# Side steps handed out behind every second weight tile instead of behind each one

## What was changed

`interleave` still adds `per` to the account `due` behind each item of the main generator, but hands out side steps only behind every second item (the first, the third, and so on), all that are due by then. At `per` 1.0 that is two steps at a time, at 1.5 three, at 1.4 two or three. The work of each step, the tiles and the total number of steps stay as they are; all six calls of `interleave` are affected, and `fill` is not.

```diff
 def interleave(main, side, per=1.0):
+
     due = 0.0
-    for _ in main:
+    for n, _ in enumerate(main):
         due += per
+        if n % 2:
+            continue
         while due >= 1:
             next(side, None)
             due -= 1
     for _ in side:
         pass
```

## The computation

```python
def first_block(x, ...):
    h = rmsnorm(x, g_mix_pre)
    mix = hybrid_mixer(h, w_in, w_out, ...)      # h @ w_in (2048x5920), NSA, MoBA, forgetting and dilated attention, @ w_out
    x = x + rmsnorm(mix, g_mix_post)
    h2 = rmsnorm(x, g_mlp_pre)
    y = square(relu(h2 @ w_up)) @ w_down         # 2048x8192, 8192x2048
    return x + rmsnorm(y, g_mlp_post)

def even_layer(x, ...):                          # @ w_in, chunked relative attention (8 heads), mLSTM (4 heads), @ w_out
def odd_layer(x, ...):                           # @ w_in, convolution and RG-LRU, gated delta rule, @ w_out
```

## Where the time went without the edit

| what | value |
|---|---|
| median of 3 runs | 2273.57 us (2272.13 to 2276.6) |
| the profiled execution, its own time | 2271.45 us |
| its span | 2270.1 us |
| busy: TensorE, VectorE, ScalarE, GpSimd | 2173.5, 1268.1, 1106.6, 158.8 us |
| mean DMA rate over the span | 173 GB/s |

### One profiled run, no edit

One profiled execution on the slowest core, in us unless ns is written; L12 is line 12 of the kernel. 1 busy time (PEld: TensorE's weight loads), 2 busy tenths in 40 slices (PEclk: granted clock), 3 DMA queues, 4 the chain that ended last, 5 costly groups with the idle time before them and its releaser, 6 DMA issues.

```text
span 2270.1 us, 28971 instructions
## 1 busy us (share of the span) xinstructions
PE 2173.5 (96%) x11637; PEld 1847.5 (81%) x11637; DVE 1268.1 (56%) x1823; ACT 1106.6 (49%) x1780; POOL 158.8 (7%) x154
## 2 busy tenths in 40 slices
PE   8999989989999999999998999999999999988889
PEld 6788878868888888888887888879988888877877
DVE  5454555565545555555566444655566557766555
ACT  6453445554444444444445445644455556675423
POOL 1001020010000000000001000000002000001231
PEclk9999999989999999999999999999999999999999
DMA  6645545445555555565655655644547645544225
GB/s 226 202 142 156 157 136 185 173 142 189 187 191 191 187 189 192 188 188 191 203 196 176 195 189 182 205 139 150 157 168 240 222 150 149 170 141 147 68 80 195
DMA packets 202470, 393.53 MB, mean 173 GB/s; under 512 B 12753, under 2 KB 51929, under 8 KB 200928
## 3 DMA queue, kind: packets, MB, share of 16 engines
q1 hardware_dynamic: 195072, 361.73, 49.7%
q0 software_dynamic: 7264, 29.95, 3.8%
HBM read 383.17 MB, written 8.45 MB: 173 GB/s over the span
## 4 chain that ended last, share of the span: by engine, by line
PE 87%; DVE 6%; ACT 4%; issue 2%; DMA 1%; POOL 0%; SPq 0%; DVEq 0%; ACTq 0%
PE gemm L1131 26%; PE gemm L1133 26%; PE gemm L1132 25%; PE bank L1114 4%; DVE w_lo L2052 2%; ACT w_hi L1647 1%; PE bank L1209 1%; ACT arena L1948 1%; PE bank L1524 1%; ACT arena L1686 0%; DMA w_raw<-in_ev_w_out 0%; DVE arena L2059 0%; PE bank L1514 0%; PE bank L1236 0%; PE bank L1235 0%
## 5 line engine op out<-in xcount | busy, mean ns | idle before, releaser
L2052 DVE TENSOR_TENSOR w_lo<-w_raw,w_hi 128x1024 fp32r<-128x1024 f32 (+5 forms) x712 | 874.3, 1233 | 724.6 <-ACT w_hi L1647 723.0
L1647 ACT ACTIVATE w_hi<-w_raw 128x1024 fp32r<-128x1024 f32 (+5 forms) x712 | 726.3, 1025 | 656.9 <-PE gemm L1133 612.8
L1131 PE MATMUL gemm<-w_hi,xA_hi 128*128 128x512 f32 (+6 forms) x1952 | 763.9, 391 | 9.7 <-DVE w_lo L2052 9.7
L1133 PE MATMUL gemm<-w_hi,xA_lo 128*128 128x512 f32 (+6 forms) x1952 | 745.3, 382 | 0.0
L1132 PE MATMUL gemm<-w_lo,xA_hi 128*128 128x512 f32 (+6 forms) x1952 | 744.9, 382 | 0.0
L1131 PEld LDWEIGHTS gemm<-w_hi,xA_hi 128*128 128x128 f32 x1952 | 371.9, 191 | 69.8 <-DVE w_lo L2052 11.9
L1133 PEld LDWEIGHTS gemm<-w_hi,xA_lo 128*128 128x128 f32 x1952 | 370.9, 190 | 60.8
L1132 PEld LDWEIGHTS gemm<-w_lo,xA_hi 128*128 128x128 f32 x1952 | 372.2, 191 | 55.8
L1131 PE MATMUL gemm<-w_hi,xB_hi 128*128 128x512 f32 x896 | 355.0, 396 | 0.0
L1133 PE MATMUL gemm<-w_hi,xB_lo 128*128 128x512 f32 x896 | 350.1, 391 | 0.0
L1132 PE MATMUL gemm<-w_lo,xB_hi 128*128 128x512 f32 x896 | 349.5, 390 | 0.0
(11 more groups left out here) (336 smaller groups left out, 1239.0 us busy)
## 6 DMA issues: line engine op xcount, KB each, us to landing
w_raw<-in_w_up SPq DMA_DIRECT2D x128, 512.0 KB, 3.6
w_raw<-in_w_down SPq DMA_DIRECT2D x128, 512.0 KB, 3.7
w_raw<-in_ev_w_in SPq DMA_DIRECT2D x112, 512.0 KB, 3.3
w_raw<-in_w_in SPq DMA_DIRECT2D x64, 512.0 KB, 3.8
w_raw<-in_od_w_in SPq DMA_DIRECT2D x64, 458.0 KB, 3.7
w_raw<-in_w_out SPq DMA_DIRECT2D x32, 512.0 KB, 3.7
w_raw<-in_ev_w_out SPq DMA_DIRECT2D x32, 512.0 KB, 4.2
w_raw<-in_od_w_in SPq DMA_DIRECT2D x32, 512.0 KB, 4.2
```

Source lines behind the costliest of these rows:

```text
L1131: pe.matmul(out, xh, hi, start=(k0 + j == 0), stop=False)
L1133: t = pe.matmul(out, xl, hi, start=False, stop=(k0 + j == nk - 1))
L1647: act.activation(k.w_hi[:, j % SPLIT_SLOTS, 0:GRAN * w], piece, ACT.Copy).then_inc(s["w_hi_made"], 1)
L2052: dve.tensor_tensor(k.w_lo[:, slot, cols], k.raw[:, j % RAW_SLOTS, cols], k.w_hi[:, slot, cols].bitcast(F32), ALU.subtract).then_inc(s["w_ ...
```

## Forecast, written ahead of the run

TensorE was taken to bound the stretches changed, busy 96% of the span. 43 newly bare links of 0.7 us make 30 us, less a third covered 20 us; 2273.6 + 20 gives about 2293 us, range 2275 to 2316 us.

## Measured

| | before | after |
|---|---|---|
| median | 2272.85 us (2270.77 to 2276.6) | 2306.23 us (2304.42 to 2306.88) |
| span of the profiled execution | 2270.1 us | 2304.3 us |
| TensorE busy | 2173.5 us | 2186.6 us |
| mean granted clock of TensorE | 0.983 | 0.977 |

The account below looks back on a forecast made before the run.

Parts of the forecast that it names:

- The price of one bare link: Attention steps: copy of p between two TensorE steps of one visit costs 0.7 us, about 0.2 handover plus 0.5 copying.
- The further 1.08 us of a w_hi conversion: Attention steps: TensorE stands 1.08 us more where ScalarE's copy of p comes behind a w_hi conversion.
- Which links are bare: Side chains' ScalarE or VectorE links without a product between neighbouring TensorE steps; 43 counted at 0.7 us, 30 us.
- 12 links: Relative attention, pace 1.0: half of neighbouring steps now touch, so 12 of 24 links become bare, 0.7 us each.
- 4 links: mLSTM, pace 1.0: half of neighbouring steps now touch, so 4 of 8 links become bare, 0.7 us each.
- A third taken as covered: All bare links: other TensorE work of the visit and ScalarE's tile of lead cover a third, leaving 20 of 30 us.
- 27 links of 0.7 us: Mixers, pace 1.5: 40 attention items with two links each; touching neighbours go from 1 to 2 of 3, baring some 27.
- The odd layer: Odd layer's interleaving: chains leave two empty slots before TensorE needs them, so nothing is added.
- The way named for a time no slower than before: Odd stretch and first mixer: TensorE's steps first, waiting chains halve, ending near 2268 us; chances faster 0.12, within 0.2% 0.13.
- chains with both ends in a visit: Mixers, every fourth tile: 67 chains at 0.76 us cost 51 us, compression some 20 us; about 2345 us.
- neighbouring pairs: Mixers, every fourth tile: 49 pairs at 0.7 us cost 34 us, wherever fed, compression 11 us; about 2319 us.

## Review

### Why the prediction was right, and where its sum was off

The main cause of the 33 us: the side steps of the four attention mixers (steps of attention and the like, put between the products of the weight tiles) now come three at a time behind every second weight tile. TensorE meets in one visit both the instruction that feeds VectorE or ScalarE and the one that needs their answer, with no product in between. With the change made in the mixers' interleaving alone the kernel took 2303.38 us against 2274.91, +28.5 us. In the full change the mixers took 414.5 us instead of 382.8; TensorE stood idle 18.8 us longer there and was busy 12.9 us longer, at a granted clock of 0.95 instead of 0.98.

- **Direction and range: right.** Slower was forecast, 2293 us with 2275 to 2316; it was 2306. No work was added, TensorE is what bounds these stretches, and what it waits for there is not won back. That the forecast of +20 us came within 14 us is partly luck: as below, it held too much for the even layer and nothing for the compression and the clock.
- **The price of one bare link: right in sum.** 0.7 us was forecast for ScalarE's copy of p (the softmax numerators) between two TensorE steps of one visit. TensorE's waits for this copy came to 4.0 us in 6 times, 0.67 us each. Its parts were misread: the copy started 0.2 us after the transposes in the kernel before because ScalarE was still at a conversion of weights to w_hi, until 129.67 us. In the kernel after the copy starts 0.04 us behind the transposes, takes 0.49 us, and TensorE goes on 0.14 us later. The further 1.08 us of a w_hi conversion did not show in any of the six waits.
- **Which links are bare: wrong in what counts as one.** The prediction stated the condition "both TensorE steps in one visit" but counted every pair of neighbouring steps, such as the copy and the multiplication. A pair costs little if the transposes that feed the copy came two tiles earlier. With two steps at a time and the other parity, which puts all 24 such pairs of the relative attention side by side, TensorE waited 5 times for them, and the stage took 161.7 us instead of 154.3: +7.4 us and not 24 times 0.7, or 17. With the change's own parity this stage cost 0.2 us where 12 links had been counted. The mLSTM did cost 4.8 us, where 4 links, 2.8 us, had been counted.
- **A third taken as covered, and the mixers' size.** For the mixers' attention the sum held 27 links of 0.7 us, less a third: 13 us. With only the attention's steps held back the kernel took 18.2 us more; in its trace the mixers took 20.2 us more, 12.4 us of idle time and 7.9 us of longer busy time. The order of work holds 26 new neighbours, but also 24 new chains with both ends in one visit: 13 through the copy, and 11 through bank 2, which every multiplication by p writes and VectorE must first have read. That second kind was not in the prediction; TensorE waited 7.6 us for it in the full change, against 4.2 us before. Nor is this count the whole of it: the 24 chains brought 11 more waits, 6.7 us in the full change, and one neighbouring pair (exponent, then transposes) cost 2.3 us.
- **Left out: the compression.** The prediction priced attention items only. The first mixer's key and value compression is a single serial chain in which nearly each step feeds the next. Held back alone, the compression cost 11.4 us, over a third of the result; the prediction gave 20 us to everything.
- **Left out: the clock.** Over a third of the mixers' cost is not waiting but longer matmul time, and the clock accounts for most of that. In the compression the granted clock fell from 0.95 to 0.87 and TensorE's busy time rose from 65.2 to 70.0 us. In one visit of it the clock fell to half while TensorE ran matmuls of 15 columns, as it had in the kernel before; there a product followed and it was back after 3.4 us, here a wait of 1.68 us followed and it stayed down for 10.2 us. The Trainium skill, in "TensorE: Matmul & The Clock Gate", section "What's actually happening", says that the throttled clock is the default and activity releases it. The trace agrees: the mixers spent 17 us at the half clock before and 38 us with the longer visits.
- **The odd layer: nearly right.** Nothing was forecast; it took 1.7 us less. The way named for a time no slower than before (TensorE's steps first in each visit, chains that shorten) did come about in the relative attention as to the order, but the chains did not shorten: 3.2 us idle against 3.1, and the stage +0.2 us.

What stays open: how the cost of a longer visit grows. With six steps at a time in the mixers the kernel took 2332.67 us against 2271.91, between what chains with both ends in a visit (2345) and neighbouring pairs (2319) would give. Why less than half of the new chains made TensorE wait is open too. Nor was the split between waiting and clock tested by itself; it is read from the traces.

### What to carry to other kernels

Where filler work on the bounding engine hides the round trips of side chains, count for each change of order how many round trips lose all their filler: both the feeding and the consuming instruction of the bounding engine in one visit, and also two users of one buffer with a reader between them. Count every chain in the stretch, the serial odd ones above all (here 20 of 104 tiles gave over a third of the cost), and add the clock: here each microsecond of new idle time in the mixers came with 0.7 us of longer matmul time. Two steps at a time cost 0 and 5 us in the even layer's two stages, three steps cost 28 us in the mixers. A parity that puts a visit right behind another engine's evacuation seems to cost too (7 us in one stage, read from the trace).

### What the runs showed of the hardware that was not expected

Longer busy time at a lower clock is a large part of the price: in the mixers 12.9 us of 31.7, with six steps at a time 29 of 59 us. And the clock differs where nothing was changed. In the run that edits only the even layer, the stretch in3 long before it took 101.1 us against 98.7 in the kernel before, with 6.7 us of idle time against 6.8; the granted clock was 0.95 against 0.98. The run that holds back only the compression leaves in3 as it was too, and took 101.1 us as well. These two, then the kernel before:

```profile
279.38:380.50 101.12, 94.41 (x520) 78.18 (x519) 56.00 (x135) 50.72 (x107) 14.59 (x8) 0.95 0.46 137
```

```profile
288.92:390.00 101.08, 94.38 (x520) 78.18 (x519) 55.99 (x135) 50.77 (x107) 14.60 (x8) 0.95 0.46 137
```

```profile
278.22:376.88 98.66, 91.82 (x521) 76.20 (x519) 55.88 (x135) 50.61 (x107) 14.59 (x8) 0.98 0.45 140
```

So a difference of 2 or 3 us between two traces of one stretch can be the clock's alone, and the stage differences above are to be read with that much doubt. The kernel before may have been traced on the fortunate side: some 2.5 us of the mixers' 31.7, and of the 20.2 with the attention alone held back, may be this and not the change's.
